# Dense sample pooling rows, later low parts, x's first third in halves and query projections at a pair's end

### What is the reference?

```
def pool_mixer(h, prefix, pos0, w_pool, pool_scale):
    full = jnp.concatenate([prefix.astype(h.dtype), h], axis=1)
    ...
    y = jnp.einsum('btgc,gcd->btgd', pooled, w_pool).reshape(b, t, d) * pool_scale
    return y, full[:, -(W_MAX - 1):]

def channel_mixer(x, g_pre, g_post, w_up, w_down):
    h = rms_norm(x, g_pre)
    y = jnp.square(jax.nn.relu(h @ w_up)) @ w_down
    return x + rms_norm(y, g_post)

...
    q = (rms_norm(zq, g_q) @ w_uq).reshape(b, t, H_A, NOPE_DIM + ROPE_DIM)
    q_nope = q[..., :NOPE_DIM]
    q_pe = apply_rope(q[..., NOPE_DIM:], cos[:, None, :], sin[:, None, :])
```

### What was edited?

Five things are altered. The last 15 rows of the samples are copied by ScalarE into a dense tile, and the store reads that tile instead of the strided one; both pooling stores are issued two slabs later. The low parts of layer 1's MLP input are made two or three slabs later (`TAILS_AT`), and the broadcast of the first MLP's rate one slab later. The first third of x is loaded as two halves, and x's last third is rounded ahead of the second weight slab. In attention the jobs are reordered, the four query jobs first, and for the third and fourth pair the first three of them stand at the last three units of the pair before last.

```diff
-JOBS = [("rest", 0, 0)] + [("q", e, half) for e in range(2) for half in range(2)] + [("k", 0, 0), ("k", 0, 1), ("v", 0, 0), ("v", 0, 1)]
+JOBS = [("q", e, half) for e in range(2) for half in range(2)] + [("rest", 0, 0), ("k", 0, 0), ("k", 0, 1), ("v", 0, 0), ("v", 0, 1)]
...
-                    x_tile(0)
+                    for ks, arrived in ((slice(0, KC // 2), x_in[0]), (slice(KC // 2, KC), x_rest)):
+                        sp.dma_start(x0[:, ks, 0:CTILES[0][1]], io["xc"][:, ks, 0:CTILES[0][1]]).then_inc(arrived.sem, 16)
...
-                        act.wait_ge(x_in[n].sem, x_in[n].at(16))
                         for k in range(KC):
+                            if k == 0:
+                                act.wait_ge(x_in[n].sem, x_in[n].at(16))
+                            if n == 0 and k == KC // 2:
+                                act.wait_ge(x_rest.sem, x_rest.at(16))
...
                     x_heads(0)
                     x_heads(1)
+                    x_heads(2)
                     head(1)
-                    x_heads(2)
...
-        JOB_AT = dict(zip((0, 1, 2, 3, 4, 6, 8, 10, 12), range(NJ)))
-        ROTATE_AT = {s + 1: n for s, n in JOB_AT.items() if JOBS[n][0] in ("rest", "q")}
+        JOB_AT, ROTATE_AT, LEFT_AT = {}, {}, {}
+        for p in range(1, PAIRS):
+            for n, o in enumerate((-3, -2, -1, 1, 2, 4, 6, 8, 10)):
+                at = max(N * (p - 1) + o, 0)
+                JOB_AT.setdefault(at, []).append((p, n))
+                if JOBS[n][0] in ("rest", "q"):
+                    ROTATE_AT.setdefault(at + 1, []).append((p, n))
+                if JOBS[n][0] == "rest":
+                    LEFT_AT[at + 2] = p
...
                         if n == 0 and p >= 2:
                             act.wait_ge(g["q_left"].sem, g["q_left"].at(p - 1))
+                            act.wait_ge(g["scores"].sem, g["scores"].at(N * (p - 1)))
+                        if what == "rest" and p >= 2:
+                            act.wait_ge(g["values"].sem, g["values"].at(NB * (p - 1)))
...
+        TAILS_AT = {0: 28, 1: 27, 2: 28}
...
+        kept_rows = ext[2][:, :, 0:DB * KEPT]
...
-                        if i == FIRST[1, 0] + 23:
+                        if i == FIRST[1, 0] + 25:
                             sp.wait_ge(g["h_one"].sem, g["h_one"].at(3 * KC))
                             sp.dma_start(io["pool_p"], ext[2][:, :, own[2]:own[2] + KEPT]).then_inc(g["pool_out"].sem, 16)
-                            sp.dma_start(io["pool_s"], full[:, :, :, DS:KEPT + DS]).then_inc(g["pool_out"].sem, 16)
+                            sp.wait_ge(g["rows_kept"].sem, g["rows_kept"].at(1))
+                            sp.dma_start(io["pool_s"].rearrange("p k b t -> p k (b t)"), kept_rows).then_inc(g["pool_out"].sem, 16)
...
-                            elif o == 7:
+                            elif o == 8:
                                 spread(FFN0(t))
...
                                 square(POST_M(t), (o - 15) // 2, y)
+                                if (t, o) == (2, 21):
+                                    act.wait_ge(g["pooled"].sem, g["pooled"].at(12))
+                                    nc.scalar.copy(kept_rows.rearrange("p k (b t) -> p k b t", b=DB), full[:, :, :, DS:KEPT + DS]).then_inc(g["rows_kept"].sem, 1)
...
-                            if 25 <= o < 29:
-                                tails(1, t, range(2 * (o - 25), 2 * (o - 25) + 2))
+                            late = o - TAILS_AT[t]
+                            if 0 <= late < 4:
+                                tails(1, t, range(2 * late, 2 * late + 2))
```

More of the change, by code:

```diff
@@ L258, in tiles_before @@
             return 3 * m + n + 1
+        x_rest = self.counter("x_rest")
         with ExitStack() as ctx:
@@ L484, in project @@
                 one.passed(16 * NZ // 2)
-            for one in x_in:
+            for one in (*x_in, x_rest):
                 one.passed(16)
@@ L1570, in _ @@
                                 scores(u)
-                        if s // N + 1 < PAIRS and s % N in JOB_AT:
-                            project(s // N + 1, JOB_AT[s % N])
+                        for job in JOB_AT.get(s, ()):
+                            project(*job)
                 @block.scalar
@@ L1600, in queries_left @@
                     def queries_left(p):
-                        act.wait_ge(g["q_rot"].sem, g["q_rot"].at(5 * p + 1))
+                        act.wait_ge(g["q_rot"].sem, g["q_rot"].at(5 * p + 5))
                         for e in range(2):
@@ L1661, in _ @@
                             out(*ended(s - 1))
[L1662 to L1666, removed]
+                        for job in JOB_AT.get(s, ()):
+                            evacuate(*job)
+                        if s in LEFT_AT:
+                            queries_left(LEFT_AT[s])
                     act.wait_ge(g["values_out"].sem, g["values_out"].at(PAIRS * NB))
@@ L1744, in _ @@
                             neg_max(s + 2)
-                        if s // N + 1 < PAIRS and s % N in ROTATE_AT:
-                            rotate(s // N + 1, ROTATE_AT[s % N])
+                        for job in ROTATE_AT.get(s, ()):
+                            rotate(*job)
                     chain.close()
@@ L2173, in dense @@
         nc, ps, io = self.nc, self.ps, self.io
-        names = ("pool_in", "rows_in", "pool_out", "stored", "out_prod", "out_done", "slab_heads", "slab_tails", "product", "emptied",
+        names = ("pool_in", "rows_in", "rows_kept", "pool_out", "stored", "out_prod", "out_done", "slab_heads", "slab_tails", "product", "emptied",
                  "u_squared", "u_head", "u_tail", "h_head", "h_tail", "squared", "summed", "root", "inverse", "spread", "applied", "scaled", "x_new",
```

### What did one profiled run look like?

The page is one execution under the profiler, slowest core; times in us unless marked ns, Lnnn a source line. Parts: engine busy times, 40 slices in busy tenths (PEclk is TensorE's granted clock), DMA queues, the critical chain, the costliest instruction groups (busy, mean ns, idle before and its releaser), DMA issues.

```text
span 3011.1 us, 64886 instructions
## 1 busy us (share of the span) xinstructions
PE 2809.7 (93%) x28245; PEld 2557.5 (85%) x28245; DVE 1397.8 (46%) x2580; ACT 882.0 (29%) x1740; POOL 433.3 (14%) x538
## 2 busy tenths in 40 slices
PE   8998888789999889899999999999999899999998
PEld 8997667676666666699999999989899899999998
DVE  3565445545555443345443444454545454443323
ACT  3102333332344343354222222121222232221111
POOL 1132222220000043230000000222211010001111
PEclk9998777776889889899999999999999999999999
DMA  3111000002000076345555565767665965556876
GB/s 125 42 43 46 4 4 4 4 4 71 10 10 1 1 229 217 122 143 191 192 194 202 197 203 194 246 209 239 210 204 194 124 213 195 195 205 243 271 258 209
DMA packets 114893, 426.47 MB, mean 142 GB/s; under 512 B 29553, under 2 KB 52498, under 8 KB 81202
## 3 DMA queue, kind: packets, MB, share of 16 engines
q1 hardware_dynamic: 88498, 264.82, 28.1%
q0 software_dynamic: 26112, 157.50, 15.5%
HBM read 280.61 MB, written 141.66 MB: 140 GB/s over the span
## 4 chain that ended last, share of the span: by engine, by line
PE 52%; DVE 2%; DMA 1%; issue 1%; ACT 1%; SPq 0%; POOL 0%; DVEq 0%; POOLq 0%
PE ps L239 47%; PE ps L2442 3%; PE ps L2382 1%; PE ps L2372 1%; DMA ds_split<-split_slabs 1%; DMA ds_raw<-w_mlp_dram 0%; PE ps L2362 0%; SPq L2302 0%; DVE ds_y L2683 0%; DVE ds_x L2692 0%; DMA ds_third<-split_slabs 0%; DVE ds_h L2705 0%; ACT ds_split L2497 0%; DVE ds_y L2844 0%; DVE ds_split L2671 0%
## 5 line engine op out<-in xcount | busy, mean ns | idle before, releaser
L239 PE MATMUL ps<-ds_h,ds_split 128*128 128x358 f32 (+1 forms) x4080 | 687.6, 328 | 13.9 <-DVE ds_y L2844 13.4
L239 PE MATMUL ps<-ds_u,ds_split 128*128 128x358 f32 (+1 forms) x4104 | 688.9, 328 | 11.1 <-DVE ds_y L2844 6.3
L239 PEld LDWEIGHTS ps<-ds_h,ds_split 128*128 128x128 f32 x4080 | 675.7, 190 | 17.8 <-DVE ds_split L2671 13.7
L239 PEld LDWEIGHTS ps<-ds_u,ds_split 128*128 128x128 f32 x4104 | 676.3, 189 | 16.2 <-issue 9.7
L2844 DVE TENSOR_TENSOR ds_y<-ds_y,ps 128x358 f32<-128x358 f32 (+1 forms) x336 | 173.2, 525 | 305.8 <-PE ps L239 305.4
L2611 ACT ACTIVATE ds_rl<-ds_rl 128x358 f32<-128x358 f32 (+1 forms) x192 | 96.6, 503 | 691.5 <-DVE ds_rl L2838 691.5
L2497 ACT CAST ds_split<-ds_raw 128x1024 fp32r<-128x1024 f32 x151 | 158.2, 1048 | 405.8 <-PE ps L239 255.6
L2838 DVE SCALAR_TENSOR_TENSOR ds_rl<-ps,ds_rstd 128x358 f32<-128x358 f32 (+1 forms) x192 | 101.6, 529 | 363.5 <-PE ps L239 358.7
L2671 DVE TENSOR_TENSOR ds_split<-ds_raw,ds_split 128x1024 fp32r<-128x1024 f32 x151 | 184.9, 1225 | 153.0 <-ACT ds_split L2497 153.0
L239 PE MATMUL ps<-h,in_split 128*128 128x358 f32 (+1 forms) x1440 | 240.9, 328 | 13.5 <-DVE h L412 13.5
L239 PEld LDWEIGHTS ps<-h,in_split 128*128 128x128 f32 x1440 | 236.6, 189 | 15.2 <-issue 11.6
(11 more groups left out here) (376 smaller groups left out, 3782.7 us busy)
## 6 DMA issues: line engine op xcount, KB each, us to landing
split_slabs<-ds_split SPq DMA_DIRECT2D x128, 1024.0 KB, 4.8
ds_split<-split_slabs POOLq DMA_DIRECT2D x85, 1024.0 KB, 5.1
ds_raw<-w_mlp_dram SPq DMA_DIRECT2D x128, 512.0 KB, 5.7
ds_third<-split_slabs POOLq DMA_DIRECT2D x43, 1024.0 KB, 5.1
sa_C<-pool_dram SPq DMA_DIRECT2D x128, 144.0 KB, 3.2
sa_C<-pool_dram POOLq DMA_DIRECT2D x128, 144.0 KB, 3.2
ds_raw<-w_out_dram SPq DMA_DIRECT2D x24, 512.0 KB, 3.5
in_raw<-w_in_dram SPq DMA_DIRECT2D x20, 512.0 KB, 3.5
```

The costliest lines, as they stand in the source:

```text
L239: last = self.nc.tensor.matmul(out, w[:, a, k, m], rhs[:, b, rk, at:at + c], start=(start and n == 0), stop=(stop and n == 2))
```

### How long did it take before?

| what | value |
|---|---|
| time, median of 3 | 3009.63 us (3008.36 to 3015.21) |
| the profiled execution's own time | 3012.79 us |
| its span | 3011.1 us |
| TensorE busy | 2809.7 us (93%) |
| VectorE busy | 1397.8 us (46%) |
| ScalarE busy | 882.0 us (29%) |
| GpSimd busy | 433.3 us (14%) |
| mean granted TensorE clock | 0.929 |

### What happened to the run time?

Run time went down by 1.6%.

The changed kernel takes 2959.69 us in the median (2959.04 to 2965.59) against 3009.63 us before: 49.94 us less, a ratio of 0.9835 with an interval of 0.9808 to 0.9862. The forecast was 2981 us, in a range of 2972 to 2991 us: the direction was right, the gain is 50 us where 29 us were forecast.

The account below looks back on a forecast made before the run. The prediction took TensorE, busy 93% of the span, to bound the kernel, so only shorter waits counted. Its terms, 12 + 8 + 6 + 1 + 2 = 29 us, gave 2981 us, range 2972 to 2991.

Parts of the forecast that it names:

- the forecast's premise: Whole kernel: TensorE is busy 93% of the span, so only what shortens its waits counts.
- The strided store of the samples' rows: Pooling mixer's last steps: a dense store lets weight loads arrive earlier, crediting 11 to 13 of a 13.4 us wait.
- The rate's broadcast one slab later: First MLP: the later broadcast removes two waits of together 6.7 us; 6 us credited.
- Attention's projection jobs: Attention: queries at a pair's end fill some short waits; 2 us gained, with 4 either way.
- what was feared: Attention, second pair's first step: three jobs on one bank cost about 2 us.
- The low parts some slabs later: Layer 1's MLP input: setting low parts apart from the residual's update saves 8 of about 11 us of waits.
- The start: Kernel's start: what x's halves give earlier is mostly given back in a 1.82 us wait; 1 us credited.
- The feared rival: Attention: VectorE's rotations delay the next pair's row maxima and TensorE's clock falls; 3017 us, chance of slower 0.01.

### Why the prediction had the direction right and the gain too small

The kernel became 50 us faster where 29 us were forecast. **The step that failed is the forecast's premise: TensorE is busy 93% of the span, so only what shortens its waits counts. It took TensorE's busy time as fixed and priced each wait by its length alone.** The runs showed that the same products also ran faster, at a higher granted clock. With RWKV left out, whose products are untouched, the changed kernel's profile is 45.6 us shorter than that of before: 24.6 us of that is less idle time, somewhat under the 29 us credited, and 21.0 us is less busy time, which was credited with nothing.

Where the busy time went is shown best at two waits of 3.4 us. Behind them the granted clock stood near its lower level of 1.2 GHz (0.51 and 0.57; 1.00 is 2.4 GHz and 0.50 is 1.2 GHz, figures between are mixed stretches), and a group of 48 products took 10.26 us, the next equal one 8.18 us. Removing the wait gives that back too. The strongest proof is a kernel in which TensorE did 3.57 us of useless products at each of these two places: nothing was won at the waits themselves, yet the kernel took 5.3 us less than before, with the clock behind both places at 1.00.

- **The strided store of the samples' rows: 12 us forecast, 15.0 us measured by the times (7 to 17 us), 13.7 us by the trace.** The mechanism was right, and the size within the noise. The store took 38.0 us to land and held up the weight loads behind it on the same queue, and TensorE stood still for 13.4 us. With the dense copy, issued two slabs later, the 480 KB land in 3.6 us and the wait is gone. With this part alone the stretch behind the last pooling product fell to 598.0 us from 611.7 to 616.5 us. The forecast kept back 0.4 to 2.4 us for loads that would still come late; none did. The Trainium skill ("DMA: Bandwidth & Descriptors", section "Why small descriptors are slow (HBM only)") says that every small piece pays a fixed overhead on its way; the trace agrees in direction, with 38.0 us for pieces of one sample's 15 rows and 3.6 us for pieces eight times as long.
- **The rate's broadcast one slab later: 6 us forecast, 12.6 us measured (7 to 20 us), 12.8 us by the trace.** This step failed by size. The two waits were 3.4 us each, 6.7 us together, and the forecast credited their length. The stretch of the output projection and the first MLP fell from 696.9 to 684.1 us: 5.7 us less idle time, as forecast, and 7.1 us less busy time behind it. With the broadcast later, the place where the clock had been 0.57 ran at 1.00. The Trainium skill ("TensorE: Matmul & The Clock Gate", section "HAM oscillation — how this bites in real kernels") describes this: a wait between two groups of products lets the array's clock drop to half, and the next group starts slow. The trace agrees, with the 0.57 and the 6 us that the two waits cost beside their length.
- **Attention's projection jobs: 2 us forecast, 12.8 us measured with this part alone (8 to 18 us).** This step failed in its reasoning. The forecast looked at how many short waits the moved jobs would fill. In total they filled none: TensorE's waits in attention were 36.4 us before and 36.3 us with the jobs moved. The moved jobs cost what was feared, 1.8 us of waits on the one PSUM bank that they all use. But TensorE's busy time in attention fell from 285.2 to 278.1 us. At two turns from one pair to the next, where query products now stand between the short ones, the granted clock rose from 0.60 to 0.84 and from 0.73 to 0.89 (0.86 and 0.91 in the changed kernel); at the last turn, where no job could be put, it stayed at 0.66 (0.69 before). Attention took 313.4 us with these places (317.2 us in the changed kernel) and 320.3 to 327.6 us in the six kernels with the old ones. A further 3 us lie ahead of the first scores: the small products of the job for the last columns now run later, at the full clock (most took 0.42 us before and 0.28 us after). What each part of this is worth is only partly shown. With the order of the jobs alone changed the turns kept their low clock (0.57, 0.69, 0.50), yet the kernel took 9.8 us less (5 to 14 us), of which the trace shows only the 3 us. So the times don't separate the places from the order; the gain of the places rests on the traces, 3 to 7 us in attention, and the rest is open.
- **The low parts some slabs later: 8 us forecast, 8.5 us by the trace.** The number came out by luck. The forecast put all of it on waits, but the idle time of the pooling stretch fell by 4.1 us only: the waits for rectified products went from 5.7 to 0.9 us, those for the sums stayed (5.2 us before, 6.0 us after). The other 4.4 us are busy time, which the forecast did not count. The stretch fell from 433.6 to 425.1 us, and neither the store alone (433.6 us) nor any other part that was tried alone shortened it. The low parts were not tried alone, so their share is read from the stretch and not shown by an experiment.
- **The start: 1 us forecast, 2.8 us measured, 1.8 to 2.8 us by the trace.** The forecast took the rounding of x's last third as fixed at 20.33 us and so most of the earlier start as given back. In the changed kernel it begins at 17.48 us; before, ScalarE waited for a weight slab and rounded that first, and the change had put x ahead of it. The times alone don't resolve a part this small (ratio 0.9988, 0.9975 to 1.0001).
- **RWKV** was 7.5 us shorter in the changed kernel's profile than in that of before, with 12.4 us less busy time. That can't be put down to the change: kernels with the same instructions there took 429.5 to 445.5 us, at granted clocks of 0.71 to 0.76.

The parts add up: 15.0 + 12.6 + 12.8 + 2.8 us by the times of single parts and 8.5 us by the trace are 51.7 us, beside 49.9 us for all together. With intervals of some 5 us either way on the three large parts this is no proof; in the changed kernel's own profile the three stretches that the jobs act on are only 8.4 us shorter than before.

The feared rival was that the moved rotations on VectorE would hold up the next pair and lower the clock in attention. The waits for VectorE's copies did grow, from 6.0 to 12.9 us, but other waits shrank by as much, and the clock there did not fall: 0.87 before, 0.88 in the changed kernel, 0.90 with the jobs alone.

### What carries over to other kernels?

Where TensorE sets the time, price a wait by its length and by the clock behind it: look at the granted clock in short windows after the wait, and compare how long equal groups of products take there. In attention, a change that put other products into stretches of many short waits went with 7 us less busy time although the waits stayed the same in total. A store of many tiny pieces is paid by whatever stands behind it on its queue; a copy of about 1 us into a dense tile took 34 us from its landing.

### What did the runs show of the hardware that was not expected?

- Two idle places of about 3.4 us each, filled with 3.57 us of useless products, made the kernel 5.3 us faster (ratio 0.9974, 0.9958 to 0.9991).
- The same RWKV instructions took 429.5 to 445.5 us in the profiles of seven kernels, one each, with the granted clock between 0.71 and 0.76. A difference of a few microseconds in such a stretch, between two single profiles, says nothing about a change.
